# Down projection of the later blocks as seven products of sums instead of eight

## The edit

In blocks 1 to 3 the activations (512 rows by 2816) and `w_down` (2816 by 1024) are each cut in four quarters, and the product is made as seven products of 256 rows by 11 tiles of 128 by 512 columns, in place of eight. Three products (1, 2, 3) use quarters of `w_down` as they are, and GpSimd cuts them into parts each time. Four (5, 6, 7, 4) use sums of quarters. In the first block these sums are made by VectorE, cut into parts by ScalarE and GpSimd, and stored in `t_split`, in 22 pieces through two buffers; the parts of `w_down` itself are no longer stored. In the later blocks VectorE makes the sums of activations. Weights now come in 77 steps of one inner tile through eight slots, 512 KB a step from `t_split` or 256 KB from `w_down`. The results of the products are added into `x_tok` by VectorE, and product 1 also by GpSimd. The inner loops of the down projection on ScalarE, VectorE and SyncE are written out. The diff, cut to its core:

```diff
+HALF_K = FT // 2
+CHUNKS = [(k, min(2, HALF_K - k)) for k in range(0, HALF_K, 2)]
+PRODUCT_ORDER = ([(p, c) for c in range(len(CHUNKS)) for p in (1, 5)]
+                 + [(p, c) for c in range(len(CHUNKS)) for p in (6, 2)]
+                 + [(p, c) for c in range(len(CHUNKS)) for p in ((3, 7, 4) if c == len(CHUNKS) - 1 else (3, 4, 7))])
+K_STEPS = [(g, p, CHUNKS[c][0] + j, j) for g, (p, c) in enumerate(PRODUCT_ORDER) for j in range(CHUNKS[c][1])]
+PRODUCT_BANK = {1: 4, 2: 4, 5: 6, 4: 6, 6: 0, 7: 0, 3: 2}
+GOES_ON = (2, 7)
+PLAIN_WEIGHTS = {1: (0, 0), 2: (1, 0), 3: (1, 1)}
+T_PLACE = {5: 0, 7: 1, 4: 2, 6: 3}
...
+SUMS_BEHIND = {-1: [("s1", 0)]}
+for _c in range(1, len(CHUNKS)):
+    SUMS_BEHIND.setdefault(2 * _c - 1, []).append(("s1", _c))
+for _c in range(len(CHUNKS)):
+    SUMS_BEHIND.setdefault(9 + 2 * _c, []).extend([("s3", _c), ("s2", _c)])
+for _c in range(len(CHUNKS)):
+    SUMS_BEHIND.setdefault(21 + 3 * _c, []).append(("s4", _c))
+SUM_ORDER = [x for g in sorted(SUMS_BEHIND) for x in SUMS_BEHIND[g]]
+SUM_OF = {5: "s1", 6: "s2", 7: "s3", 3: "s4"}
...
-        w_split = nc.dram_tensor("w_split", [UNITS, P, 2 * UNIT], F32, kind="Internal").ap()
+        w_split = nc.dram_tensor("w_split", [U_DOWN, P, 2 * UNIT], F32, kind="Internal").ap()
+        t_split = nc.dram_tensor("t_split", [4, P, HALF_K, 2, 512], F32, kind="Internal").ap()
...
+        def left_operand(p, c):
+            k, n = CHUNKS[c]
+            return {1: lambda: left(k, n, 0), 2: lambda: left(HALF_K + k, n, 0), 3: lambda: left(HALF_K + k, n, 0),
+                    4: lambda: left(HALF_K + k, n, 1), 5: lambda: s1(c), 6: lambda: left(k, n, 0),
+                    7: lambda: left(k, n, 1)}[p]()
+        def part_of(t, g):
+            n = CHUNKS[PRODUCT_ORDER[g][1]][1]
+            return t[:, g % 2, 0:256 * n].rearrange("p (k n) -> p k n", k=n)
...
+            def first_down():
+                quarters = w_down.rearrange("(a k p) (c n) -> k p a c n", a=2, p=P, c=2)
+                def sums_in(g):
+                    if g >= 2:
+                        sp.wait_ge(t_stored[g % 2], 4 * U_DOWN + 32 * (g // 2))
+                    at = slice(256 * (g % 2), 256 * (g % 2 + 1))
+                    for a in range(2):
+                        sp.dma_start(t_buf[g % 2][:, 0, 512 * a:512 * (a + 1)].rearrange("p (c n) -> p c n", c=2),
+                                     quarters[g // 2, :, a, :, at]).then_inc(t_loaded[g % 2], 16)
+                def sums_out(g):
+                    sp.wait_ge(t_lo_ready, g + 1)
+                    at = slice(256 * (g % 2), 256 * (g % 2 + 1))
+                    for l in range(2):
+                        sp.dma_start(t_split[:, :, g // 2, l, at].rearrange("t p n -> p t n"),
+                                     t_buf[g % 2][:, l, :].rearrange("p (t n) -> p t n", t=4)).then_inc(t_stored[g % 2], 16)
+                for m in range(24):
+                    n, i = m // 12, m % 12
+                    k = 2 * i if i < 10 else 20
+                    unit(0, m % 4, U_DOWN + m, (U_DOWN + m) // 4, raw(m % 4, 2), wdown[:, k:k + 2, n * 512:(n + 1) * 512]
+                         if i < 8 else wdown[:, (16, 18, 20, 20)[i - 8]:(16, 18, 20, 20)[i - 8] + 2, n * 512:(n + 1) * 512])
+                    if m >= 3:
+                        sums_out(m - 3)
+                    if 1 <= m <= 2 * HALF_K:
+                        sums_in(m - 1)
+                    if m == 7:
+                        sp.wait_ge(conv_out_taken, 18)
+                        for t in range(TILES):
+                            x_rows(0, t)
+                sums_out(2 * HALF_K - 1)
+                for x in range(2):
+                    sp.wait_ge(t_stored[x], 4 * U_DOWN + 32 * HALF_K)
+                final_gain()
+            def later_down(b):
+                for q, (g, p, k, j) in enumerate(K_STEPS):
+                    slot = k_slot(q)
+                    if k_before(q) is None:
+                        sp.wait_ge(unit_done, b * UNITS + U_DOWN - 3 + slot // 2)
+                    else:
+                        sp.wait_ge(k_done, b * (STEPS - 1) + (k_before(q) + 2 - STEPS))
+                    if p in PLAIN_WEIGHTS:
+                        a, c = PLAIN_WEIGHTS[p]
+                        sp.dma_start(k_given[:, slot, :],
+                                     w_down[(HALF_K * a + k) * P:(HALF_K * a + k + 1) * P, 512 * c:512 * (c + 1)]).then_inc(
+                                         k_loaded[slot], 16)
+                    else:
+                        if q < 4:
+                            for x in range(2):
+                                sp.wait_ge(t_stored[x], 4 * U_DOWN + 32 * HALF_K)
+                        sp.dma_start(k_slots[:, slot].rearrange("p a n -> p (a n)").bitcast(F32),
+                                     t_split[T_PLACE[p], :, k, :, :].rearrange("p a n -> p (a n)")).then_inc(k_loaded[slot], 16)
+                    if q == NEXT_X_AT[0]:
+                        sp.wait_ge(act_ready, FT * (b + 1))
+                    if q in NEXT_X_AT:
+                        x_rows(b, NEXT_X_AT.index(q))
+                    if q == 50:
+                        final_gain()
...
+            def sums_low(g):
+                pool.wait_ge(t_hi_ready, g + 1)
+                t = t_buf[g % 2]
+                nc.gpsimd.tensor_tensor(t[:, 0, :].bitcast(F32R), t[:, 0, :], t[:, 1, :], ALU.subtract).then_inc(t_lo_ready, 1)
+            for m in range(24):
+                if m >= 3:
+                    sums_low(m - 3)
+                units(U_DOWN // 4 + m // 4, (m % 4,))
+            sums_low(2 * HALF_K - 1)
+            def k_parts(b):
+                for r, q in enumerate(PLAIN_STEPS):
+                    slot, n = k_slot(q), len(PLAIN_STEPS)
+                    given, hi, lo = k_given[:, slot, :], k_slots[:, slot, 1, :], k_slots[:, slot, 0, :]
+                    pool.wait_ge(k_loaded[slot], k_load(b, q))
+                    nc.gpsimd.tensor_scalar(hi, given, 1.0, 1.0, ALU.mult, ALU.mult).then_inc(w_hi_ready, 1)
+                    pool.wait_ge(w_hi_ready, n * b + (UNITS + r + 1 - n))
+                    nc.gpsimd.tensor_tensor(lo, given, hi.bitcast(F32), ALU.subtract).then_inc(w_ready, 1)
+                    if 18 <= r < 24:
+                        i = r - 18
+                        t, c = (0, 1, 2, 3, 2, 3)[i], (1, 1, 1, 1, 0, 0)[i]
+                        pool.wait_ge(first_copied, b)
+                        if i == 0:
+                            pool.wait_ge(part_added, 10 * b - 6)
+                        x = x_tok[:, t, 512 * c:512 * (c + 1)]
+                        nc.gpsimd.tensor_tensor(x, x, first_part[:, t % 2, :], ALU.add).then_inc(first_added, 1)
...
+            def down_by_halves(b):
+                for q, (g, p, k, j) in enumerate(K_STEPS):
+                    slot, bank0 = k_slot(q), PRODUCT_BANK[p]
+                    if j == 0:
+                        pe.wait_ge(act_lo_ready, GROUPS * b + (2 * FT + g + 1 - GROUPS))
+                    if k == 0:
+                        if p == 6:
+                            pe.wait_ge(act_ready, FT * (b + 1))
+                        if p == 2:
+                            pe.wait_ge(first_copied, b)
+                        if p == 4:
+                            pe.wait_ge(part_added, 10 * b - 6)
+                        if p == 7:
+                            pe.wait_ge(part_added, 10 * b - 4)
+                    if p in PLAIN_WEIGHTS:
+                        pe.wait_ge(w_ready, len(PLAIN_STEPS) * b + (UNITS + PLAIN_STEPS.index(q) + 1 - len(PLAIN_STEPS)))
+                    else:
+                        pe.wait_ge(k_loaded[slot], k_load(b, q))
+                    for t in range(2):
+                        cols = slice(256 * j + P * t, 256 * j + P * (t + 1))
+                        last = three(ps[:, bank0 + t, :], (act_hi[:, g % 2, cols], act_lo[:, g % 2, cols]),
+                                     (k_slots[:, slot, 1, :], k_slots[:, slot, 0, :]), k == 0 and p not in GOES_ON,
+                                     k == HALF_K - 1, goes_on=p in GOES_ON)
+                        if t == 0 and q in (71, 73, 75):
+                            last.then_inc(unit_done, 21 if q == 71 else 1)
+                    if q == STEPS - 1:
+                        last.then_inc(unit_done, 1)
+                    else:
+                        last.then_inc(k_done, 1)
+                    if q == step_end(g) and g - ROWS_AT in (0, 3, 6, 9):
+                        t = (g - ROWS_AT) // 3
+                        if t == 0:
+                            pe.wait_ge(x2_ready, 8 * b + 4)
+                        row_transposes(8 * b + 8, t, 4, 1)
...
+                def sums_high(g):
+                    act.wait_ge(t_ready, g + 1)
+                    t = t_buf[g % 2]
+                    nc.scalar.copy(t[:, 1, :].bitcast(F32R), t[:, 0, :]).then_inc(t_hi_ready, 1)
...
+                def part_high(g):
+                    p, c = PRODUCT_ORDER[g]
```

(148 more changed lines are left out.)

177 lines of the change are left out of this document (129 added, 48 removed).

## The computation

```python
def conv_ffn(h, prev, w_a, w_b, conv_w, conv_b, w_down):
    T = h.shape[1]
    a = h @ w_a
    b = h @ w_b
    ext = jnp.concatenate([prev.astype(a.dtype), a], axis=1)
    ac = conv_b + sum(conv_w[j] * ext[:, j:j + T] for j in range(CONV_W))
    y = (jax.nn.gelu(ac, approximate=False) * b) @ w_down
    return y, ext[:, -(CONV_W - 1):].astype(prev.dtype)
...
    x = x + jnp.concatenate([y_pool, y_rec], axis=-1) @ w_out
    y_ffn, conv_new = conv_ffn(rmsnorm(x, n2), conv_prev, w_a, w_b, conv_w, conv_b, w_down)
    return x + y_ffn, pool_new, S_new, conv_new
...
    y_prompt = rmsnorm(xp, final_g)[:, N_META:]
```

## Where the time went without the edit

| | |
|---|---|
| median of 3 runs | 2571.65 us (2567.12 to 2578.09) |
| profiled execution, its span | 2573.1 us |
| TensorE matmul busy | 2489.9 us (97%), 13263 instructions |
| VectorE busy | 1207.3 us (47%) |
| ScalarE busy | 717.0 us (28%) |
| GpSimd busy | 449.7 us (17%) |
| mean granted TensorE clock | 0.987 |
| DMA moved | 489.03 MB, mean 190 GB/s |
| the chain that ended last | TensorE 88%, VectorE 6%, issue 2%, DMA 2% |

### Its profile

The page is one execution under the profiler, slowest core; times in us unless marked ns, Lnnn a source line. Parts: engine busy times, 40 slices in busy tenths (PEclk is TensorE's granted clock), DMA queues, the critical chain, the costliest instruction groups (busy, mean ns, idle before and its releaser), DMA issues.

```text
span 2573.1 us, 36513 instructions
## 1 busy us (share of the span) xinstructions
PE 2489.9 (97%) x13263; PEld 2109.4 (82%) x13263; DVE 1207.3 (47%) x2297; ACT 717.0 (28%) x1457; POOL 449.7 (17%) x331
## 2 busy tenths in 40 slices
PE   7898999999999999999999999999999999999997
PEld 7778789999777888888887888888887887888886
DVE  6968465333346864221246774221236774321234
ACT  4214232222223332111233342211233342211133
POOL 4526246555550110000000020000000020000000
PEclk9979999999999999999999999999999999999999
DMA  7641357776757424555656423555655623455653
GB/s 250 215 149 51 125 199 267 249 261 249 278 211 268 156 87 165 191 192 183 237 196 227 183 83 131 213 191 185 235 196 196 231 99 131 180 191 184 234 201 134
DMA packets 145350, 489.03 MB, mean 190 GB/s; under 512 B 8881, under 2 KB 79778, under 8 KB 96025
## 3 DMA queue, kind: packets, MB, share of 16 engines
q1 hardware_dynamic: 136747, 482.58, 52.0%
q10 hardware_dynamic: 8472, 4.75, 0.6%
HBM read 375.45 MB, written 112.02 MB: 189 GB/s over the span
## 4 chain that ended last, share of the span: by engine, by line
PE 88%; DVE 6%; issue 2%; DMA 2%; ACT 1%; POOL 1%; SPq 0%; DVEq 0%; ACTq 0%
PE ps L567 23%; PE ps L569 23%; PE ps L568 22%; PE ps L633 11%; PE ps L788 3%; PE ps L614 1%; PE ps L813 1%; DMA w_both<-w_split 1%; PE ps L820 1%; POOL w_both L543 0%; DVE arena L2022 0%; PE ps L926 0%; PE ps L598 0%; DVE arena L1838 0%; DVE arena L2054 0%
## 5 line engine op out<-in xcount | busy, mean ns | idle before, releaser
L567 PE MATMUL ps<-h_hi,w_both 128*128 128x512 f32 (+1 forms) x1536 | 586.8, 382 | 3.1 <-issue 3.1
L569 PE MATMUL ps<-h_lo,w_both 128*128 128x512 f32 (+1 forms) x1536 | 583.2, 380 | 0.0
L568 PE MATMUL ps<-h_hi,w_both 128*128 128x512 f32 (+1 forms) x1536 | 579.5, 377 | 0.0
L568 PEld LDWEIGHTS ps<-h_hi,w_both 128*128 128x128 f32 x1536 | 288.8, 188 | 58.9
L569 PEld LDWEIGHTS ps<-h_lo,w_both 128*128 128x128 f32 x1536 | 288.3, 188 | 59.5
L567 PEld LDWEIGHTS ps<-h_hi,w_both 128*128 128x128 f32 x1536 | 288.2, 188 | 59.0 <-issue 4.0
L567 PE MATMUL ps<-w_both,act_hi 128*128 128x512 f32 (+1 forms) x748 | 297.4, 398 | 2.0 <-DVE x_tok L2136 1.8
L569 PE MATMUL ps<-w_both,act_hi 128*128 128x512 f32 (+1 forms) x748 | 296.2, 396 | 0.0
L568 PE MATMUL ps<-w_both,act_lo 128*128 128x512 f32 (+1 forms) x748 | 295.4, 395 | 0.0
L2213 DVE TENSOR_TENSOR act_lo<-arena,act_hi 128x512 fp32r<-128x512 f32 (+1 forms) x176 | 139.2, 793 | 328.3 <-ACT act_hi L1527 327.9
L633 PE MATMUL ps<-h_hi,w_both 128*128 128x304 f32 (+1 forms) x1664 | 288.7, 296 | 2.0 <-ACT arena L1333 0.8
(11 more groups left out here) (252 smaller groups left out, 3284.2 us busy)
## 6 DMA issues: line engine op xcount, KB each, us to landing
w_both<-w_split SPq DMA_DIRECT2D x288, 1024.0 KB, 4.8
w_split<-w_both SPq DMA_DIRECT2D x96, 1024.0 KB, 6.2
w_raw<-in_w_down SPq DMA_DIRECT2D x24, 512.0 KB, 4.3
w_raw<-in_w_a SPq DMA_DIRECT2D x22, 512.0 KB, 4.2
w_raw<-in_w_b SPq DMA_DIRECT2D x22, 512.0 KB, 4.2
w_raw<-in_w_in SPq DMA_DIRECT2D x20, 512.0 KB, 4.5
x_tok<-in_x_prompt SPq DMA_DIRECT2D x16, 512.0 KB, 7.0
arena<-in_x_prompt SPq DMA_DIRECT2D x16, 512.0 KB, 6.9
```

The lines of the kernel that those rows point to most:

```text
L567: nc.tensor.matmul(out, lhs[0], rhs[0], start=first, stop=False)
L568: nc.tensor.matmul(out, lhs[1], rhs[0], start=False, stop=False)
L569: return nc.tensor.matmul(out, lhs[0], rhs[1], start=False, stop=last)
```

## Measured

Run time went up by 3.2%.

The kernel became slower: 2654.26 us (median of 4, 2647.77 to 2655.39) against 2569.43 us, a ratio of 1.0315 (95% interval 1.0291 to 1.0339). The profiled execution's span went from 2573.1 to 2652.6 us, 79.5 us more.

| | before, us | after, us | difference, us |
|---|---|---|---|
| start of the first down projection | 623.05 | 617.51 | -5.5 |
| first down projection | 163.43 | 242.05 | +78.6 |
| from there to the second | 461.89 | 472.61 | +10.7 |
| second, third and fourth down projection | 126.51, 126.52, 126.47 | 120.90, 121.17, 121.62 | -5.6, -5.4, -4.9 |
| the two stretches between them | 463.62, 463.74 | 469.86, 469.61 | +6.2, +5.9 |

The account below looks back on a forecast made before the run. TensorE was taken to bound the kernel, one matmul every 0.2315 us. 2571.65 - 45.8 (fewer matmuls) + 18 (later blocks' waits) + 27 (first block) = about 2571 us, no change; range 2540 to 2602.

Parts of the forecast that it names:

- The gross gain of the later blocks: Later blocks' down projections: 462 matmuls for 528, 66 x 0.2315 = 15.3 us a block, 45.8 us in three.
- 6 us of waits a block: Later blocks' down projections: waits from feeding TensorE, in groups of one 1.39 us step; 18 us in all.
- the larger weight traffic would fit: Later blocks: weight transfers rise to about 284 GB/s, next rows on top; still fits, given 240 GB/s at share 0.66.
- 27.8 us that were to be left in three blocks: Later blocks: the gross gain of 45.8 us less 18 us of waits.
- The term of the first block, 27 us: First block: loading, summing, cutting and storing sums, with SyncE's waits for stores, costs 27 us, part of it idle TensorE.
- An idle TensorE at the border behind the first block: Border of first two blocks: SyncE awaits the last store before the next first weights; part of the 27 us.
- 17 us for two pieces against TensorE's 13.9: First block: two pieces loaded, summed, cut, stored in about 17 us; TensorE's two pairs, 30 matmuls each, last 13.9 us.
- a slower VectorE beside GpSimd (1.25 for 0.74 us): Later blocks: VectorE's added work runs beside GpSimd, where a subtraction took 1.25 instead of 0.74 us.

## Afterwards

### Why the prediction was wrong

The forecast was 2571 us, within 2540 to 2602; the kernel took 2654.3 us. The main cause is the work on the sums of weights in the first block: it cost about 89 us, for which the prediction had 27.

- **The gross gain of the later blocks, 15.3 us each from 66 fewer matmuls at 0.2315 us, was right as a count, but not as a gain.** A later down projection became 4.9 to 5.6 us shorter. I took 6 us of waits a block; some 10 us went there. About 7 of these are in 20 us in which GpSimd is busy 9.75 us of 10, cutting weights and adding product 1, while VectorE, beside it, normalizes the next rows: TensorE starts 55 matmuls where 86 fit. This part is read from the trace and no run took GpSimd's additions away. That the larger weight traffic would fit was right: it reached 286 GB/s, and TensorE waited for no load there. Of the 27.8 us that were to be left in three blocks, hardly any showed: with the first block left as before, the kernel took 2565.5 us against 2568.1.
- **A cost at the border of the later blocks was not in the sum at all.** In the profiled execution TensorE stands 5.05 us at the end of a block, where it stood 1.48, and then runs at a granted clock of 0.50, the lower of its two levels (1.2 GHz), for about 5 us after that idle time. The stretch between two down projections grew by 6 us there, which cancels the 5.4 us of the down projection. The gap is put down to nothing the profile shows, and one instruction packet falls into it. Over all profiled runs, such gaps with a packet inside lasted 3.7 to 5.1 us and those without 1.5 to 2.3 us; both kinds occur with the same code, so this cost comes and goes. The Trainium skill ("Runtime: NRT & Kernel Launch", Instruction fetch mechanics) says that a taken branch to code that isn't at hand must fetch it before the engine goes on; the packets agree with that, but no run here isolates it, or shows why the kernel before has none at its two borders and the changed kernels one at nine of 14.
- **The term of the first block, 27 us, was the step that failed: it cost about 89 us** (its down projection 163.4 to 242.1 us, and 10.7 us behind it). With the first block left as before, and the later blocks changed, the kernel took 2565.5 us, some 89 us less than with the whole change. An idle TensorE at the border behind the first block was foreseen, and came: 7.54 us.
- **I saw one ring, a round of waits that ends where it began; there are two, and with both a round takes 10.7 us, where TensorE needs 6.95 for a pair.** I reckoned 17 us for two pieces against TensorE's 13.9. The first ring is SyncE's: it issues the stores of a piece, waits for them before it loads the buffer again, and gives out the next weights only behind that. With the arithmetic left out and this wait kept, a round took 9.7 us and the kernel 2624.1 us; with the wait gone too and all bytes still moved (319 GB/s), 2576.0 us. The second ring goes through GpSimd, VectorE and ScalarE: each handles sums and pairs in one fixed order, and VectorE's work stands where GpSimd's subtraction overlaps it (a sum of 0.42 us then took up to 2.6). With the stores left out and the arithmetic kept, a round took 9.5 us and more, and the kernel still 2648.1 us. So without the engines' ring 30 of the 89 us came back, and without SyncE's 6; only without both is the time back. The Trainium skill ("SBUF — State Buffer", Who interferes with whom) says that a VectorE instruction with two inputs in SBUF contends with a GpSimd instruction that reads SBUF, through ports which they share under an exclusive lock. The trace agrees: a sum begun at 705.37 us beside a GpSimd subtraction that ended at 707.70 us ended at 707.99 us. How much of the ring this wait makes up stays open, as no run took it away by itself.
- **What I read as a slower VectorE beside GpSimd (1.25 for 0.74 us) was the right effect, but too small and charged in one place only.** I charged it to the later blocks and as a factor. Where it shows at a sum, it is a wait to the end of GpSimd's instruction, and it is part of a ring in the first block.
- **A one-off was missed:** the loads of the next block's rows stand behind SyncE's waits, and ScalarE, which works in order, waited 18.75 us for them and TensorE 19.7 us. Loaded a step earlier, the wait was 2.8 us, but the first down projection only 6.9 us shorter: the rest came back as other waits. The kernel took 2643.4 instead of 2654.3 us, in part by shorter gaps at the later borders.
- **The waits came with a lower clock.** Idle time was 59 us of the first down projection, and with a mean granted clock of 0.86 the same matmuls took 183 us of busy time instead of 161. I had not reckoned with these 22 us. Where a ring sets the pace, slower matmuls only fill idle time, so how much of the 22 us lengthened the down projection is not shown.

### What to carry to other kernels

Work that no engine lacks the capacity for can still set the pace when it goes through several engines in fixed orders: add up the whole round through all of them, with its waits, and hold it against the time that the main engine gives it. When such a round is too long, look for a second one before mending the first: here either of two was enough to hold a slow pace, so that each experiment that removed one looked like a refutation. A saving of matmuls is worth only what the engines that feed them can follow, and an idle TensorE can cost twice, once for the gap and once for a lower clock after it: here 5.05 us idle were followed by about 5 us at a granted clock of 0.50.

### What had not been expected of the hardware

- The DMA engines ran at a share of 0.94 and 319 GB/s for 164 us of the first block, with TensorE busy for 162 of them: so much traffic cost TensorE nothing where nobody waited for a certain transfer.
- The same stores landed after 4.0 us (median) when SyncE had issued the last load of weights 2 to 5 us before, and after 6.8 us when it had issued one just before. The two runs differ also in the arithmetic, so the order is not shown to be the only reason.
- A VectorE sum of 256 columns took 0.42 us, or up to 2.6 us when it began beside a GpSimd subtraction of 1024 columns; in two traces the 14 of 44 first sums that overlapped a GpSimd instruction were all slow, and the other 30 all quick.
- TensorE's idle time between two rounds of the block loop was 3.7 to 5.1 us when an instruction packet lay inside it (nine gaps), and 1.5 to 2.3 us when none did (seven).
